# Spreading a side computation of modulation sums over other places of a two-layer mixer kernel, and issuing its weight loads one stream step later

### What does this kernel compute?

```python
def _modulate(x, cond, p):
    mod = jax.nn.silu(cond) @ p['w_ada'] + p['b_ada']      # 2048 x 6144 per layer
    shift, scale, gate = jnp.split(mod[:, None, :], 3, axis=-1)
    h = _rmsnorm(x, p['g_pre']) * (1 + scale) + shift
    return h, gate

def _latent_layer(x, c, cache, p, ang_row, ang_col):
    h, gate = _modulate(x, c, p)
    (qa, ka, va, za, ga, ba, cq, ckv, kr, zb,
     qc, kc, vc, oc, zc, ic, fc) = _split_proj(h, p['w_in'])
    ...
    y = jnp.concatenate([out_a, out_b, out_c], axis=-1) @ p['w_out']
    return x + gate * _rmsnorm(y, p['g_post'])
```

### What was edited?

The first spot of every mLSTM head gets four steps instead of three and its last spot three instead of four. Layer 0's stage "in" gets 32 steps instead of 24: its first spot moves from behind the sum of ckv squares to ahead of it and takes five, and each of the seven spots behind it is filled. Layer 0's stage "out" gets 48 steps instead of 56, on its first 12 tiles. The load of block i is issued behind the half three after the place of step i-2, instead of two after it. The number of steps stays 176, and so do their instructions and loads.

```diff
-MLSTM_SPOTS = (3, 1, 1, 1, 1, 1, 4)
-IN_SPOTS = (4, 2, 4, 2, 4, 4, 4)
-OUT_SPOTS = (4,) * 14 + (0,) * 2
+MLSTM_SPOTS = (4, 1, 1, 1, 1, 1, 3)
+IN_SPOTS = (5, 4, 3, 4, 4, 4, 4, 4)
+OUT_SPOTS = (4,) * 12 + (0,) * 4
...
             for i, count in enumerate(IN_SPOTS):
-                spots[l, "in", 0, i] = (inner + 12 + 2 * i + (2 if i > 0 else 0), count)
+                spots[l, "in", 0, i] = (inner + 10 + 2 * i + (2 if i > 1 else 0), count)
...
             for i in range(len(MOD_AT)):
-                at = MOD_AT[i - MOD_SLOTS] + 2 if i >= MOD_SLOTS else MOD_AT[0] - 6
+                at = MOD_AT[i - MOD_SLOTS] + 3 if i >= MOD_SLOTS else MOD_AT[0] - 6
                 behind.setdefault(at, []).append(i)
...
                     B.wait("act", f"cq squared{k}")
                     B.link(tt(wt(8), wt(8), wt(14 + 2 * (k % 2)), ALU.add), "cq squares")
+                mod_steps(l, "in", 0, 0)
                 B.wait("act", "ckv squared1")
                 B.link(tt(wt(7), wt(14), wt(16), ALU.add), "ckv squares")
-                mod_steps(l, "in", 0, 0)
+                mod_steps(l, "in", 0, 1)
...
-                    mod_steps(l, "in", 0, j - 6)
+                    mod_steps(l, "in", 0, j - 5)
```

### What does the profiler show before the change?

How to read it: one execution, slowest core, us unless ns; L and a number is a source line. 1 busy time by engine, 2 the same in 40 slices (tenths; PEclk the granted TensorE clock), 3 DMA queues, 4 the chain that set the end, 5 groups by cost and what they waited for, 6 DMA issues and landing times. The chain is left out here.

```text
span 3162.8 us, 63199 instructions
## 1 busy us (share of the span) xinstructions
PE 2956.2 (93%) x26338; PEld 2742.0 (87%) x26338; DVE 1602.9 (51%) x3166; ACT 821.4 (26%) x1666; POOL 2083.2 (66%) x2491
## 2 busy tenths in 40 slices
PE   7999989999999999999979989989999999999996
PEld 2698879899999988889968888979999998887996
DVE  1655665556664534457654755673665511444112
ACT  2432334211112223320043442332111222333000
POOL 4475455477778774458857555455777888453886
PEclk9999999999999999999989999999999999999998
DMA  9421121144553421135531211122554322112223
GB/s 406 155 87 53 39 67 64 37 127 135 147 136 120 148 86 42 41 136 174 188 137 62 67 61 51 42 66 76 147 147 126 94 73 70 47 47 70 82 75 116
DMA packets 112558, 319.82 MB, mean 101 GB/s; under 512 B 16976, under 2 KB 30416, under 8 KB 111120
## 3 DMA queue, kind: packets, MB, share of 16 engines
q1 hardware_dynamic: 81536, 263.38, 26.4%
q10 hardware_dynamic: 30736, 52.40, 4.8%
HBM read 302.65 MB, written 13.08 MB: 100 GB/s over the span
## 5 line engine op out<-in xcount | busy, mean ns | idle before, releaser
L556 POOL TENSOR_SCALAR w_hi<-raw 128x256 fp32r<-128x256 f32 x1216 | 1067.4, 903 | 1009.7 <-PE projection L663 531.6
L563 POOL TENSOR_TENSOR w_lo<-raw,w_hi 128x256 fp32r<-128x256 f32 x1232 | 965.6, 814 | 6.3 <-ACT w_hi L1185 6.3
L661 PE MATMUL projection<-h_hi,w_hi 128*128 128x320 f32 x2304 | 741.8, 322 | 10.4 <-POOLq L568 4.5
L662 PE MATMUL projection<-h_lo,w_hi 128*128 128x320 f32 x2304 | 712.8, 309 | 1.1 <-issue 1.1
L663 PE MATMUL projection<-h_hi,w_lo 128*128 128x320 f32 x2304 | 712.8, 309 | 0.0
L603 PE MATMUL projection<-h_hi,w_hi 128*128 128x320 f32 x1984 | 618.5, 312 | 22.4 <-POOLq L568 20.0
L605 PE MATMUL projection<-h_hi,w_lo 128*128 128x320 f32 x1984 | 613.7, 309 | 0.0
L604 PE MATMUL projection<-h_lo,w_hi 128*128 128x320 f32 x1984 | 613.5, 309 | 0.0
L661 PEld LDWEIGHTS projection<-h_hi,w_hi 128*128 128x128 f32 x2304 | 435.3, 189 | 17.9 <-issue 9.1
L662 PEld LDWEIGHTS projection<-h_lo,w_hi 128*128 128x128 f32 x2304 | 435.4, 189 | 1.6 <-issue 1.6
L663 PEld LDWEIGHTS projection<-h_hi,w_lo 128*128 128x128 f32 x2304 | 434.4, 189 | 0.0
(11 more groups left out here) (411 smaller groups left out, 4402.9 us busy)
## 6 DMA issues: line engine op xcount, KB each, us to landing
raw<-in_w_stream SPq DMA_DIRECT2D x308, 512.0 KB, 3.6
mod_weights<-in_w_mod SPq DMA_DIRECT2D x160, 384.0 KB, 3.1
work<-in_w_ada SPq DMA_DIRECT2D x37, 512.0 KB, 6.8
work<-rows ACTq DMA_DIRECT2D x32, 320.0 KB, 4.6
xo<-rows ACTq DMA_DIRECT2D x32, 320.0 KB, 5.0
aux<-in_w_ada SPq DMA_DIRECT2D x18, 512.0 KB, 6.8
xo<-in_x ACTq DMA_DIRECT2D x1, 5120.0 KB, 18.1
work<-in_x ACTq DMA_DIRECT2D x16, 320.0 KB, 4.9
```

Of the source, the lines that this page charges most:

```text
L556: nc.gpsimd.tensor_scalar(w_hi[:, s, cs, :], raw[:, s, cs, :], 1.0, None, ALU.mult).then_inc(split_part, 1)
L563: nc.gpsimd.tensor_tensor(w_lo[:, s, cs, :], raw[:, s, cs, :], w_hi[:, s, cs, :].bitcast(F32), ALU.subtract).then_inc(split_part, 1)
L661: mm(o, w_hi[:, half, c, :], h_hi[:, k, hs], start=(k == 0), stop=False)
L662: mm(o, w_hi[:, half, c, :], h_lo[:, k, hs], start=False, stop=False)
```

### How fast was the old version?

| | before |
|---|---|
| time, median of 3 (lowest to highest) | 3168.43 us (3164.74 to 3169.72) |
| the profiled execution's own time, and its span | 3164.74 us, 3162.8 us |
| TensorE matmul busy | 2956.2 us, 93% |
| GpSimd busy | 2083.2 us, 66% |
| VectorE busy | 1602.9 us, 51% |
| mean granted TensorE clock | 0.981 |
| VectorE, sums (L1604) waiting for their blocks | 58.7 us + 17.2 us |
| loads of modulation blocks: size, median from issue to landing | 384 KB, 3.1 us |
| loads of stream halves: size, median from issue to landing | 512 KB, 3.6 us |

### Did it help?

The kernel now needs 0.88% more time.

| | before | after |
|---|---|---|
| time, median of 4 (lowest to highest) | 3166.59 us (3161.75 to 3169.72) | 3194.11 us (3188.50 to 3200.65) |
| span of the profiled execution | 3162.8 us | 3202.3 us |
| TensorE matmul busy | 2956.2 us | 2966.1 us |
| VectorE, sums (L1604) waiting for their blocks | 75.9 us | 243.0 us |
| loads of modulation blocks, median from issue to landing | 3.1 us | 4.3 us |

The ratio is 1.0088, 95% interval 1.0068 to 1.0108: the changed kernel is slower by about 28 us. Every ratio in this text is the one on record with its interval; it is not the quotient of the two medians, and differs from it by up to 0.001. The profiled execution of after is 39.5 us longer than that of before, so its stages show somewhat more than the median difference.

The account below looks back on a forecast made before the run. TensorE, busy 93% of the span, was taken to bound the kernel. Removable waits of 8.5 us, with under 1 us more in the heads, less some 3.5 us, gave about -5 us: 3163.5 us, 8 times in 10 within 3156 to 3171 us.

Parts of the forecast that it names:

- worth 8.5 us of TensorE's waits: Layer 0's "in" and "out": loads one half later stop holding up the stream, removing 3.7 and 4.8 us of TensorE's waits.
- under 1 us: mLSTM heads: the further removable part of TensorE's waits for GpSimd, beside the 8.5 us in "in" and "out".
- moving eight steps from "out" to "in": Layer 0: worth nothing by itself, since VectorE has room where the modulation steps run.
- the 4.8 us that TensorE waits for GpSimd: Layer 0's "out": GpSimd's waits for stream halves that came through to TensorE, all 4.8 us held removable.
- I take off some 3.5 us: Deduction from the gain: the queue waits again at the five-step spot ahead of the ckv squares, and steps get blocks later.
- way to 3177 us: Heads' first spot: steps ending 2 us past the transposes lose 16 us over eight heads; slower by over 0.2%: 0.10.
- a stretch of 7.89 us: Heads' first spot: the queue's own block there, which should go although the fourth step's load leaves later.

### Why was the prediction wrong?

**The main cause.** The changed kernel is slower because in the mLSTM heads the blocks of the modulation sums now leave one stream half later while the first spot of a head, whose sums TensorE waits for ahead of its transposes, has one step more. The heads' part of the change alone, with "in" and "out" as before, made the kernel slower by 1.03% (0.88% to 1.19%); the whole change made it slower by 0.88% (0.68% to 1.08%). It takes both halves: by the profiled executions the two stretches of heads grew by 10.6 us with the late loads alone, by 3.3 and 8.8 us in the two kernels with the fourth step and early loads there, and by 27 to 32 us in the three that had both. That is a missed deadline. With the fourth step and early loads TensorE waited for no step ahead of the heads' transposes. With late loads and the old spots it waited 12.9 us in all, in ten waits, six of them at the heads' last spots; one of the ten was over 2 us long. In the changed kernel it waited ahead of the transposes of k and v in every one of the eight heads, 1.58 to 3.46 us each, 17.3 us in all, and 4.3 us more in the heads for finished groups of sums.

**Step: with the loads one half later the queue no longer waits for VectorE, so the stream is no longer held up, worth 8.5 us of TensorE's waits.** Right for the stream and close in size as a count of waits, though not by the way given: the queue still waited for VectorE's steps in 103 places instead of 159, 272.6 us instead of 474.7 us, only without harm to the stream. In the changed kernel GpSimd no longer waited for stream halves in "in" and "out" of layer 0 (13.8 and 17.1 us before), and TensorE's waits for GpSimd at the first matmul of those projections (L603) fell from 20.0 to 11.3 us over the whole kernel. In the heads (L661), where the forecast gave under 1 us, they fell from 4.5 to 1.1 us. With the loads late in "in" alone and nothing else changed, that stage took 170.4 us instead of 177.7 us and the kernel was faster by 0.13% (0.01% to 0.25%).

**Step: moving eight steps from "out" to "in" is worth nothing by itself.** Not borne out. With all the new spots, the heads' too, and the old loads the kernel took 0.44% more (0.32% to 0.55%), and "in" took 193.0 us instead of 177.7 us. The 32 steps of "in" held the queue so that GpSimd waited 24.1 us for halves there (13.8 us before) and TensorE 16.8 us for GpSimd (5.8 us before). With late loads this cost is mostly gone, and waits of TensorE for finished groups of steps stand in its place; "in" came out at 178.0 us, as before.

**Step: in "out" the 4.8 us that TensorE waits for GpSimd can be had.** It missed the other side of the exchange. The 4.8 us of waits for GpSimd did go, and 10.6 us of waits for VectorE came. VectorE, in the middle of a spot of four steps, waited for the third block, and the start of the next pair of tiles, for which TensorE waits, stands behind that spot in VectorE's order; "out" and the end of layer 0 took 246.7 us instead of 241.5 us. These are VectorE's waits for blocks in "out" of layer 0, first before and then after:

```profile
DVE wb L1604 <- DMA mod_weights<-in_w_mod: 13.2, 15, 1.9
```

```profile
DVE wb L1604 <- DMA mod_weights<-in_w_mod: 49.1, 13, 5.1
```

**Step: "I take off some 3.5 us" for steps that get their blocks later and for the five-step spot of "in"; the heads' loss stood apart, as a way to 3177 us, with a chance of 0.10 for slower.** This is the step that failed: where the sum took off 3.5 us, the two stretches of heads alone grew by 32.1 us. The forecast named the right place: the steps of a head's first spot ended 3.9 us ahead of the transposes, and eight heads could lose 2 us each. It priced only the fourth step, 2.1 us, and left the later load without a price, because a stretch of 7.89 us in which the queue seemed blocked should go. That figure was misread: it runs from the first to the last of three issues of the queue, with the wait for VectorE's step between them, and in the changed kernel the same row is 9.37 us long. In the second head of layer 0, times from the head's first instruction on VectorE:

| us | before | after |
|---|---|---|
| third block issued | 2.3 | 4.9 |
| first instruction on it | 7.6 | 11.7 |
| last instruction of the spot ends | 9.8 | 16.0 |

So the late issue costs 2.60 us, the landing 1.47 us and the fourth step 2.08 us, 6.15 us in all against a slack of 3.92 us: a wait of 2.2 us, and the trace shows 2.22 us. The issue is later because it now stands behind a half that may leave only when its slot is free. That the landing is longer because 512 KB left 0.37 us ahead of it is inferred: the median of all block loads is 3.1 us before and 4.3 us after, that of the halves 3.6 us in both, and in the changed kernel the blocks that left within 1 us behind a half landed in 4.5 us, the others in 3.7 us. The page "DMA: Bandwidth & Descriptors" of the Trainium skill, section "Queues, rings and completion order", says that SyncE's loads share one row of rings and that each DMA engine consumes its descriptors in ring order; the longer landing agrees with that.

**The size of a wait.** The forecast's way to 3177 us had the waits nearly right, 16 us against 17.3 us. It took a wait as costing its own length, and that was too little. In the heads TensorE was idle for 19.1 us more, and its matmuls took 13.0 us more at a mean granted clock of 0.98 and 0.99 instead of 1.00. About 1.8 us of the 13.0 come without late loads too (675.8 us of busy time with the new spots and early loads in the heads, against 674.0 us); 80 more of the small matmuls that turn the sums fall within these stretches, 1.0 us. The other 11.2 us go with the clock: 0.02 of 362.1 us and 0.01 of 354.9 us are 10.8 us. With late loads and the old spots the clock of both stretches rounds to 1.00, and there the waits cost no more than their length. Around the 2.22 us wait the changed kernel shows (columns as above: length, PE, PEld, DVE, ACT, POOL, granted clock, DMA share, GB/s):

```profile
738.00:748.00 10.00, 9.84 (x68) 9.57 (x66) 2.66 (x6) 0.45 (x1) 6.52 (x10) 1.00 0.64 224
748.00:750.00 2.00, 0.00 (x0) 0.00 (x0) 1.91 (x4) 0.00 (x0) 2.00 (x3) 1.00 0.56 129
750.00:752.00 2.00, 1.94 (x11) 1.97 (x11) 0.00 (x0) 0.70 (x1) 2.00 (x4) 0.55 1.00 378
752.00:756.00 4.00, 4.00 (x26) 4.00 (x25) 3.54 (x8) 0.36 (x1) 2.00 (x3) 0.80 0.41 120
756.00:760.00 4.00, 4.00 (x31) 4.00 (x30) 3.93 (x7) 2.80 (x7) 0.00 (x0) 1.00 0.21 85
```

After 2 us of idle time the granted clock is 0.55, close to the lower of the engine's two levels, 1.2 of 2.4 GHz, and is back at full speed within 6 us. That loses 2.00 x 0.45 + 4.00 x 0.20 = 1.7 us on top of the wait. The page "TensorE: Matmul & The Clock Gate" of the Trainium skill, section "What's actually happening", says that the clock is gated by how busy the engine has been of late and that the slower level is the default; the rows agree.

**What stays open.** The two profiled executions differ by 39.5 us and the medians by 28 us, and each kernel has one profiled execution, 6 us below its median in some and 12 us above it in one, so the stage figures are good to some microseconds only. That the late loads in "in" gave the kernel about 4 us, and the stage 7.3 us, was not followed further. That the five-step spot of "in" costs anything by itself was not tried. Nor was it tried whether the loss in "out" goes if only "in" keeps its late loads and new spots.

### What carries over to other kernels?

When one queue carries two kinds of loads, issuing one kind later can free the other, and takes time from the consumer of the first: before moving it, find for each consumer the instruction of the critical engine that waits for it, and read the slack there, not the average. Price the move as three terms, the later issue (when the load ahead of it may leave), the longer landing behind that load, and any work added in the same stretch, and set their sum against the slack: here each was below it, the first two together, 4.1 us, had used it up, and the third made every head wait. A short wait on TensorE costs more than its length if the clock drops after it.

### What did the runs show of the hardware that was not expected?

An idle time of TensorE of little more than 2 us can be followed by matmuls at about half the clock, and need not be. Behind each of the eight waits of the changed kernel stand ten transposes, in two groups of five. Behind waits of 1.58, 1.73 and 1.77 us the second group kept its usual length, 0.71 us; behind waits of 2.22, 2.29, 2.35 and 3.46 us it took 1.27 us, and behind the eighth, 1.89 us, 1.13 us. But with the heads' part of the change alone a wait of 2.29 us was followed by 0.71 us at a granted clock of 1.00, and with late loads and only the heads' split another of 2.10 us by the same. So the length of the wait alone did not decide it, and what did stays open. A block of 384 KB issued 0.37 us behind one of 512 KB could be used 6.8 us after its issue, and 5.3 us after it with no half directly ahead of it.
